# Sums of squares of queries and keys: two rounded products of split squares in place of one fp32 product

**Profile.** The page is one execution under the profiler, slowest core; times in us unless marked ns, Lnnn a source line. Parts: engine busy times, 40 slices in busy tenths (PEclk is TensorE's granted clock), DMA queues, the critical chain, the costliest instruction groups (busy, mean ns, idle before and its releaser), DMA issues.

```text
span 899.9 us, 11331 instructions
## 1 busy us (share of the span) xinstructions
PE 847.4 (94%) x4120; PEld 675.6 (75%) x4120; DVE 576.1 (64%) x643; ACT 474.4 (53%) x551; POOL 82.2 (9%) x106
## 2 busy tenths in 40 slices
PE   3989999999999899999999999499999999999983
PEld 3757777777877678888888887188888888887772
DVE  5446436766745886324435525889889888987880
ACT  6355535454455252322342323357888888777870
POOL 5310000000000110100000000011121112111100
PEclk9999999999999999999999999799999999999996
DMA  7421112222113022322225474259999999999971
GB/s 215 133 95 47 47 47 86 77 74 94 49 47 94 0 94 66 123 94 94 93 94 187 151 264 196 94 227 385 390 372 365 367 388 373 364 373 381 383 253 24
DMA packets 60171, 164.23 MB, mean 182 GB/s; under 512 B 9592, under 2 KB 10705, under 8 KB 60130
## 3 DMA queue, kind: packets, MB, share of 16 engines
q1 hardware_dynamic: 51504, 145.89, 44.0%
q0 software_dynamic: 4464, 12.66, 6.1%
q10 hardware_dynamic: 4162, 5.13, 1.7%
HBM read 154.16 MB, written 13.11 MB: 186 GB/s over the span
## 4 chain that ended last, share of the span: by engine, by line
PE 70%; DMA 15%; DVE 7%; ACT 5%; issue 2%; POOL 0%; SPq 0%; ACTq 0%; DVEq 0%; POOLq 0%
PE bank L1810 19%; PE bank L1812 19%; PE bank L1811 19%; DMA mstage<-in_w_exp_up 6%; DMA mstage<-in_w_exp_gate 5%; DMA mstage<-in_w_exp_down 4%; ACT whi L689 2%; DVE wlo L702 1%; PE bank L1926 1%; PE bank L1957 1%; PE bank L1942 1%; DMA xin<-in_x 1%; PE bank L1914 1%; PE bank L2058 1%; PE bank L1840 1%
## 5 line engine op out<-in xcount | busy, mean ns | idle before, releaser
L702 DVE TENSOR_TENSOR wlo<-mstage,whi 128x2048 fp32r<-128x2048 f32 x96 | 218.1, 2291 | 31.7 <-ACT whi L689 31.6
L689 ACT ACTIVATE whi<-mstage 128x2048 fp32r<-128x2048 f32 x96 | 183.5, 1919 | 41.5 <-PE bank L1812 36.0
L702 DVE TENSOR_TENSOR wlo<-stage,whi 128x2048 fp32r<-128x2048 f32 (+1 forms) x40 | 89.6, 2239 | 108.4 <-ACT whi L689 107.8
L1810 PE MATMUL bank<-hTh,whi 128*128 128x512 f32 x368 | 149.8, 407 | 0.0
L1812 PE MATMUL bank<-hTh,wlo 128*128 128x512 f32 x368 | 143.9, 391 | 0.0
L1811 PE MATMUL bank<-hTl,whi 128*128 128x512 f32 x368 | 143.8, 391 | 0.0
L689 ACT ACTIVATE whi<-stage 128x2048 fp32r<-128x2048 f32 (+1 forms) x40 | 74.9, 1873 | 79.2 <-PE bank L1812 76.1
L1810 PE MATMUL bank<-whi,xTh 128*128 128x512 f32 x256 | 103.2, 403 | 1.8 <-DVE wlo L702 1.8
L1812 PE MATMUL bank<-whi,xTl 128*128 128x512 f32 x256 | 100.2, 392 | 0.0
L1811 PE MATMUL bank<-wlo,xTh 128*128 128x512 f32 x256 | 99.7, 390 | 0.0
L1810 PEld LDWEIGHTS bank<-hTh,whi 128*128 128x128 f32 x368 | 69.4, 189 | 16.6 <-issue 2.8
(11 more groups left out here) (379 smaller groups left out, 1320.5 us busy)
## 6 DMA issues: line engine op xcount, KB each, us to landing
mstage<-in_w_exp_gate SPq DMA_DIRECT2D x32, 1024.0 KB, 12.9
mstage<-in_w_exp_up SPq DMA_DIRECT2D x32, 1024.0 KB, 12.5
mstage<-in_w_exp_down SPq DMA_DIRECT2D x32, 1024.0 KB, 12.5
stage<-in_w_in SPq DMA_DIRECT2D x28, 1024.0 KB, 5.0
stage<-in_w_branch SPq DMA_DIRECT2D x6, 1024.0 KB, 5.1
stage<-in_w_out SPq DMA_DIRECT2D x4, 1024.0 KB, 5.2
xin<-in_x SPq DMA_DIRECT2D x4, 512.0 KB, 5.4
x<-in_x SPq DMA_DIRECT2D x4, 512.0 KB, 7.4
```

Of the source, the lines that this page charges most:

```text
L689: nc.scalar.activation(whi[:, s, :, 0:n], source_of(u)[:, :, 0:n], ACT.Copy).then_inc(hi_ready, 1)
L702: nc.vector.tensor_tensor(wlo[:, s, :, 0:n], source_of(u)[:, :, 0:n], whi[:, s, :, 0:n].bitcast(F32), ALU.subtract).then_inc(lo_ready, 1)
L1810: t.matmul(out, lhs[0], rhs[0], start=start, stop=False)
```

**Starting point.**

- time, median of 3 runs: 902.53 us (900.46 to 904.86)
- profiled execution, its time / its span: 902.04 us / 899.9 us
- TensorE busy: 847.4 us, 94%
- VectorE, ScalarE, GpSimd busy: 64%, 53%, 9%
- the fp32 products of L1914: 8, as 16 recorded passes, 48.4 to 91.0 us
- TensorE's waits for the squares: 3.5 us in 3 waits, longest 2.7 us
- TensorE busy and granted clock, 40 to 60 us: 16.84 of 20 us, 0.91
- the same, 60 to 75 us: 15.00 of 15 us, 1.00
- the same, 75 to 95 us: 19.67 of 20 us, 1.00
- the same, 95 to 110 us: 15.00 of 15 us, 1.00

**Task.**

```python
def rms_norm(x, gain):
    xf = x.astype(jnp.float32)
    y = xf * lax.rsqrt(jnp.mean(xf * xf, axis=-1, keepdims=True) + EPS)
    return (y * gain.astype(jnp.float32)).astype(x.dtype)

def forgetting_attention(q, k, v, f_logit, q_gain, k_gain):   # 512 tokens, 8 heads of 64
    q = rms_norm(q, q_gain) * (hd ** -0.5)
    k = rms_norm(k, k_gain)
    c = cumsum(log_sigmoid(f_logit))
    ...                                     # softmax(q k^T + c_i - c_j, causal) @ v

def _layer(x, ...):
    h = rms_norm(x, norm_mix)
    proj = h @ w_in                         # 1024 -> 7456 columns
    ...                                     # attention, gated linear attention, SSD mixer
    x = x + jnp.sum(gates * proj_b, axis=2) @ w_out
    x = x + hierarchical_moe(rms_norm(x, norm_ffn), ...)   # 16 experts
    return x
```

**Modification.** The square is split as the weights are. ScalarE copies it, rounded, to `qsh`; VectorE subtracts to get `qsl`, in its place in the common order (where it had nothing to do for `square` before); TensorE multiplies the block matrix, held as fp32r in `blk64r`, with `qsh` and then with `qsl` into the same bank. GpSimd makes `blk64r` once, among its constants.

```diff
+        qsh = at("qsh", Z0 + 4, [P, 2, T], F32R)
+        qsl = at("qsl", Z0 + 8, [P, 2, T], F32R)
+        blk64r = at("blk64r", 22, [P, P], F32R)
...
             step(g.tensor_copy(acsw[0:64, :], flat[0:64, :]))
+            step(g.tensor_copy(blk64r[:, :], blk64[:, :]))
...
                     step(a.activation(qsq[:, m % 2, :], (foxq if m < 4 else foxk)[:, m % 4, :], ACT.Square),
                          sq_done, m + 1)
+                    if m == 0:
+                        act.wait_ge(full[4], turn(4, "small") + 1)
+                    step(a.activation(qsh[:, m % 2, :], qsq[:, m % 2, :], ACT.Copy), sqh_done, m + 1)
...
+                elif kind == "square":
+                    m = it[1]
+                    dve.wait_ge(sqh_done, m + 1)
+                    step(v.tensor_tensor(qsl[:, m % 2, :], qsq[:, m % 2, :], qsh[:, m % 2, :].bitcast(F32), ALU.subtract),
+                         sql_done, m + 1)
...
-                    pe.wait_ge(sq_done, m + 1)
-                    t.matmul(whole(b), blk64[:, :], qsq[:, m % 2, :], start=True, stop=True).then_inc(full[b], 1)
+                    pe.wait_ge(sql_done, m + 1)
+                    t.matmul(whole(b), blk64r[:, :], qsh[:, m % 2, :], start=True, stop=False)
+                    t.matmul(whole(b), blk64r[:, :], qsl[:, m % 2, :], start=False, stop=True).then_inc(full[b], 1)
```

More of the change, by code:

```diff
@@ L595, in build @@
              "wsm_zero", "wsmh_done", "wsml_done", "z_done", "lnv_done", "rows_done", "toktr_done", "eacs_done"))
+        sqh_done, sql_done = sem("sqh_done"), sem("sql_done")
         sq_done, qrs_done, qn_done, min_done, prob_done, pv_done, oAh_done, tanh_done = (sem(n) for n in (
```

**Predicted.** The prediction took TensorE to set the pace where the change acts. Delays less savings of 2.3 us plus 1.2 us of clock made 3.5 us slower, 906.0 us, range 902.5 to 909.0 us.

**Outcome.** The kernel now needs 0.52% more time.

The changed kernel takes 905.89 us (median of 20 runs, 902.2 to 909.69) against 901.0 us before (20 runs, 899.25 to 904.86). The ratio is 1.0052, 95% interval 1.0039 to 1.0066: slower by 4.7 us by the ratio (the medians themselves lie 4.9 us apart). The profiled execution took 906.47 us, with a span of 904.6 us.

A forecast was written before the change was run, and what follows sets the result against it.

The forecast's parts named there:

- within 0.5%: Whole kernel: time within 0.5% of the kernel before, chance 0.66; slower by over 0.5% had 0.29, faster 0.05.
- The late start of product 4: First keys product: subtraction queues behind VectorE's cumulative sums, so it starts near 83.1 us, not 79.2 us: 3.9 us late.
- The balance of all delays less the savings: Over all eight products, before any clock cost: 2.3 us slower.
- The saving: At each of eight products, two rounded passes cost 0.46 us instead of 0.86 us for fp32: 3.2 us saved.
- The longer chain at product 1: Before product 1, added ScalarE copies and a VectorE subtraction start it about 1.9 us later.
- 0.7 us late: Delay left after products 2 and 3: 1.9 us from product 1 less 1.2 us.
- The clock: After the new idle stretch above 3 us, the granted clock dips: up to 1.8 us, counted as 1.2 us.
- The strongest way to be slower: Clock dip costs its full 1.8 us and products 5 or 6 wait behind VectorE's delayed bank copies: 908.5 us.
- The way to be faster: Only the saved passes count: about 899.5 us; faster by over 0.5% had chance 0.05.
- TensorE sets the end: TensorE is busy nearly all of the first 110 us and releases all that follows, so a delay there moves the end.

The follow-up runs named there:

- the two filled kernels: Unread TensorE products added in waits: changed kernel, 9, 14, 16 before products 0, 1, 4, 903.87 us; kernel before, 12 before product 1, 900.19 us.

**Why the prediction was right, and where it was off.**

The time was 905.9 us, forecast 906.0 with a range of 902.5 to 909.0. That the two agree to 0.1 us is luck. The forecast added 3.5 us to a median of three runs, 902.53 us; the median of 20 runs is 901.0 us, and the change cost 4.7 us. The change is slower by 0.52% (interval 0.39 to 0.66), forecast 0.39%. I gave "within 0.5%" the larger chance; the median lies just beyond that bound, with the bound inside the interval.

The eight products are numbered 0 to 3 for the queries and 4 to 7 for the keys.

**Main cause.** One wait decides it: the product for the first part of the keys (product 4) now needs a subtraction on VectorE, and VectorE, which works in order, has 4.4 us of the linear-attention gates' work, the cumulative sums and two steps ahead of them, in front of it. TensorE stood idle for 3.8 us there, and worked at the lower clock behind it (granted clock 0.83 from 75 to 95 us, before 1.00). With the sums moved behind the first score and nothing else changed, the changed kernel took 901.87 us, 1.0000 of the kernel before, instead of 1.0052; the same move in the kernel before gave 1.0000. So the place of the sums ahead of the subtraction is shown to be the cause.

**The late start of product 4: right in kind, and too small once the clock is taken out.** Forecast was a start 3.9 us late. Measured from the same instruction ahead of it, a weight split on VectorE, it is 3.3 us in the two profiles (37.8 instead of 34.5 us). But the forecast compared with an old start that held a clock drop of 1.7 us behind product 1 (granted clock 0.83 from 50 to 60 us). That drop is not always there: with only the sums moved, the same kernel has the same wait and a granted clock of 1.00 in that stretch. With TensorE kept busy in its waits in both kernels, so that no clock was lost there, the product starts 37.7 instead of 32.8 us behind the split: 5.0 us late. The balance of all delays less the savings, forecast at 2.3 us, then comes to 3.4 us.

**The saving.** Forecast 0.40 us for each of eight products, 3.2 us in all, from 0.86 to 0.46 us. The profile shows 0.46 us. It is real, but it is less than the waits which the split brought.

**The longer chain at product 1.** Forecast 1.9 us for two more ScalarE copies and a subtraction. Measured from the weight split ahead of it, the product starts after 12.4 us instead of 10.2 us, 2.1 us later. Right. What I missed is that product 0 waits too, 1.95 us. The clock fell behind that wait instead of behind product 1, where it had fallen in the profile before, and there the lost time was hidden in the next wait. So behind the four query products, at the small transposes (70.3 us before, 69.0 us after), TensorE was 0.6 us early by the same measure, where I had reckoned 0.7 us late. With only the queries split the kernel took 904.64 us (1.0035), so this credit cannot be counted on.

**The clock: mis-sized behind product 4, near in the balance by luck.** I counted 1.2 us, and 1.8 us as the worst. Behind product 4 the next product follows after 5.6 us, and after 3.3 us with the clock kept up: 2.3 us. (The granted clock of 0.83 over 20 us would give 3.4 us, but for about 0.9 us of it TensorE still stood idle.) Against this stands what I did not count: the kernel before loses clock too, behind product 1, and the changed kernel lost it in the profile where it was hidden in a wait. With TensorE kept busy in its waits by idle products the time fell from 1.0052 to 1.0023 of the kernel before, by 2.6 us; the same in the kernel before gave 1.3 us (0.9985). So the clock costs the changed kernel about 2.6 us and the kernel before 1.3 us, a difference of 1.3 us. The difference of the two filled kernels, 3.4 us, is what the delays cost without it, with the 3.2 us of savings already taken off; 3.4 and 1.3 make the 4.7 us. By the intervals each of these gains is uncertain by 1 to 2 us, so the share of the clock in the difference is not settled, only that delays alone already make the change slower (1.0023, interval 1.0011 to 1.0035, at equal mean clock).

The Trainium skill, TensorE: Matmul & The Clock Gate, section "Wait — 56ns, not 53.3ns?", gives starts 0.427 us apart for matmuls of 512 columns at 1.2 GHz and 0.216 us at 2.4 GHz; the trace has 0.43 and 0.23 us, the second a little above the page. Its section "What's actually happening" says of a kernel's start that the number of matmuls at the lower clock varies from run to run of one kernel. Of drops in the middle of a kernel the traces show the like: at 305 to 325 us the same code had a granted clock of 0.91 in one profile and 0.83 in another.

**The strongest way to be slower**, full clock cost and waits at products 5 or 6, came half true: the clock cost more (2.3 us behind product 4), but those products had no wait. Its 908.5 us held 1.9 us for them that no sum derived. The way to be faster, only the saved passes, comes to 899.3 us by the forecast's own numbers, not 899.5.

**TensorE sets the end.** Right: counted from the weight split, 3.4 us were lost at the first score product, and they were still there 750 us later with what came on top (5.4 us behind the last transposes of expert rows, where the work starts at 856.8 instead of 852.0 us).

**What stays open.** A first try had moved the sums only behind the last square; there they delayed the scaling of the keys, TensorE waited 1.9 us at the first score, and the time stayed at 905.67 us. And the queries alone (1.0035) and the keys alone (1.0052) lose more in sum than the whole change does (1.0052). Where the clock falls in each may explain it, but one profile of each does not show it; that of the keys alone is of an execution of 902.93 us, 3 us below its median. Nor is it shown why, with the wait at product 4 gone, the 3.2 us saved bring no gain; the waits at products 0 and 1 and the clock behind them (0.74 from 50 to 60 us in that profile) are the likely reason.

**What to carry to other kernels.**

A cheaper matmul is paid for by whoever prepares its operands: look first at what stands ahead of the new preparing step in that engine's order, not only at its own 0.7 us. When two engines hand over in series to a third that sets the pace, its idle time can cost more in clock behind it (here 2.3 us behind a wait of 3.8 us); weigh a new wait with a share for that. If the profile that you forecast from holds such a drop itself, an old start read from it is later than in other executions, and a delay looks smaller than it is. A long step that nobody needs soon belongs behind the urgent ones, but check what it will then stand in front of.

**What the runs showed of the hardware.**

The lower of TensorE's two clock levels came behind waits as short as 1.95 us: the two rounded products at 49.2 us in the changed kernel were followed by weight products 0.43 us apart.

```profile
49.21 0.67 PE L1927 MATMUL bank<-qsh,blk64r 128*128 128x512 f32 x1 [1.95 <-DVE qsl L1399]
49.67 0.63 PE L1928 MATMUL bank<-qsl,blk64r 128*128 128x512 f32 x1
50.10 0.63 PE L1823 MATMUL bank<-hTh,whi 128*128 128x512 f32 x1
50.53 0.63 PE L1824 MATMUL bank<-hTl,whi 128*128 128x512 f32 x1
```

With the same wait of 2.7 us before product 1, the clock fell in the profile of the kernel before but stayed at 1.00 from 50 to 60 us in that of the kernel before with the sums moved. A good part of the spread of one kernel's times goes with it: executions of the kernel before at a mean granted clock of 0.982 took 899 to 901 us, those at 0.976 about 904 us.
